# GpSimd's half of a convolution waits for VectorE's rotation of the queries

## The chip, the cores and the metric

The kernel runs on one core of a Trainium2 chip: TensorE (PE) for matrix products, VectorE (DVE), ScalarE (ACT) and GpSimd (POOL) for the element work, SyncE (SP) for issuing most transfers. The metric is the device time of one execution in microseconds, the median of several runs.

## The reference

One sequence of 256 positions, width 1024, goes through two decoder layers in float32. What matters here is the even layer's mixer. One projection of the normed input gives the columns of two mixers side by side:

```
u = rmsnorm(h, mix_norm) @ w_in
q, k, v, qi, ki, wi, xg, xr = _split(u, ...)
q = partial_rope(q); k = partial_rope(k); qi = partial_rope(qi); ki = partial_rope(ki)
o_a = dsa_mixer(q, k, v, qi, ki, wi)        # indexer scores, top 64 keys, softmax attention
o_b = rglru_mixer(xg, xr, ...)              # xc = width-4 causal convolution of xr, two gates from xc, scan, GeLU
h = h + concatenate([o_a, o_b]) @ w_out
```

`partial_rope` rotates the first 16 of each head's 64 columns. In `rglru_mixer` both gates are sigmoids of products with the convolved `xc`, so no gate can start before the whole convolution is done.

## The kernel before, in words

Each engine runs a program written out by hand, in order; semaphores tie the programs together. The weights come in panels of 1 MB; ACT rounds each half panel into `whi` (`splits`, L705) and DVE forms the rest `wlo` (`splits`, L1237); PE then makes three products per tile (L1935 to L1937).

The stretch in question is the even layer's mixer. PE projects the chunks `ki_wi`, `kv_qi`, `xr`, `q`, `xg`. ACT evacuates them into `u`. The `xr` columns are turned by PE and stored by ACT as `xrT` (L783), the width-512 channels in 4 blocks of 128 partitions; the semaphore `lt_sb` reaches 2 when both halves of the sequence are there.

The convolution `xc` of these 4 blocks is shared out: DVE does blocks 0 and 1 (`CONV_DVE = 2`; L1413 and L1416, 8 operations of 256 columns) and raises `conv_done`; POOL does blocks 2 and 3 (L666 and L668, 8 operations of 512 columns, each waiting for the one before it through `step`) and raises `conv_pool`.

DVE's program in this stretch is: first top-64 search; halves 1 and 2 of the `xg` weights (`splits`, 2 operations); the rotation of the queries (`rope(U_Q, HEADS)`, L1325 to L1330, 12 small operations), which raises `roped` to 2; half 3 of the `xg` weights; its share of the convolution; the scores of the second block of queries (L1350 to L1358) and half of their top-64 search; the masked logits of block 0 (`masked(0)`, `masked(1)`, L1384 and L1386); the rest of the search; `masked(2)`.

PE's program is: first panel of `xg`; `turn_q`, which waits for `roped` at 2 and transposes the rotated queries (L1990); second panel of `xg`; the logits of block 0 (L2057); `gates_of_recurrence` (L2039), which waits for `conv_done` and `conv_pool`; transposes of `xg` (L1995); then the transposes of the probabilities (L2069) and the logits of block 1 (L2057). ACT in between applies the sigmoids to the gates (L837), then the exponentials of the logits (`exps(0)`, `exps(1)`, L814), then stores the turned `xg` (L783), on which the logits of block 1 wait.

The lines that tie PE to the two halves of the convolution:

```
pe.wait_ge(conv_done, 1)
pe.wait_ge(conv_pool, 1)
```

After its 8 operations POOL issues the loads of the norm gains (L676), the first of them for the feed-forward norm.

Of the kernel before, what the change touches and what calls it, by code (L numbers as in the profile page):

```python
# [264 lines left out]
def build(nc, w, x, p, const, small, out):  # L265
# [151 lines left out]
    def par(name, **dims):  # L417
        v = sml[:, SMALL[name][0]:SMALL[name][1]]
        return v.rearrange("p (a b) -> p a b", **dims) if dims else v
# [10 lines left out]
    with ctx:  # L430
        ps = ctx.enter_context(nc.psum_tensor("ps", [P, 8, 512], F32))

        def sem(name):
            return ctx.enter_context(nc.semaphore(name))
# [16 lines left out]
        roped = sem("roped")  # L451
# [48 lines left out]
        def expert_in(laps, at, n):  # L500
# [4 lines left out]
            return raw_in[(starts["experts"] + q) % RAW], (laps + ((starts["experts"] + q) // RAW + 1)) * 16  # L505

        offsets = np.cumsum([0] + [n * P * width for _, _, n, _, width in panels[:starts["experts"]]]).tolist()
        after = panels[starts["experts"] + NE * NEXP:]
        offsets += np.cumsum([offsets.pop()] + [n * P * width for _, _, n, _, width in after]).tolist()

        def panel_dram(i):

            _, _, n, _, width = panels[i]
            at = offsets[i if i < starts["experts"] else i - NE * NEXP]
            return w["panels"][at:at + n * P * width].rearrange("(p k c) -> p k c", p=P, c=width)
# [102 lines left out]
        @block.gpsimd  # L618
        def _(pool):
            steps = [0]  # L620

            def step(ins):

                steps[0] += 1
                ins.then_inc(pool_seq, 1)
                pool.wait_ge(pool_seq, steps[0])

            def unit_inputs(i):

                hs = slice(i * HPU, (i + 1) * HPU)  # L630

                def by_head(ap):
                    return ap.rearrange("p (h d) -> p h d", h=HPU)

                def spread(ap):
                    return ap.unsqueeze(2).to_broadcast([P, HPU, HD])

                if i % 2 == 0:
                    pool.wait_ge(bk_sb, i // 2 + 2)
                if i == 0:  # L640
                    pool.wait_ge(cum_exp, 1)
                if i >= 2:
                    pool.wait_ge(y_ps, i - 1)
                for c in range(NT):
                    ins = pool.tensor_tensor(by_head(xdt[:, i % 2, c, :]), by_head(xt[:, c, i * UW:(i + 1) * UW]),
                                             spread(dts[:, 0, c, hs]), ALU.mult)
                ins.then_inc(xdt_done, 1)
                pool.wait_ge(xdt_done, 2 * i + 1)
                pool.tensor_tensor(by_head(xtl[:, i % 2, :]), by_head(xdt[:, i % 2, 0, :]), spread(dec[:, 0, hs]),
                                   ALU.mult).then_inc(xdt_done, 1)  # L650
                if i == 0:
                    pool.wait_ge(cb_ps, 1)
                elif i >= 2:
                    pool.wait_ge(y_sb, i - 1)
                for c in range(NT):
                    ins = pool.tensor_tensor(by_head(dx[:, i % 2, c, :]), by_head(xt[:, c, i * UW:(i + 1) * UW]),
                                             spread(par("d_skip")[:, hs]), ALU.mult)
                ins.then_inc(dx_done, 1)


            pool.wait_ge(lt_sb, 2)
            ks = slice(CONV_DVE, LRU_K)
            shape = [P, LRU_K - CONV_DVE, SEQ]
            for j in (3, 0, 1, 2):
                wj = par("lru_w", a=LRU_K)[:, ks, j:j + 1].to_broadcast(shape)
                step(pool.tensor_tensor((xc if j == 3 else gi)[:, ks, :], xrT[:, ks, j:j + SEQ], wj, ALU.mult))  # L666
                add = gi[:, ks, :] if j != 3 else par("lru_b")[:, ks].unsqueeze(2).to_broadcast(shape)
                ins = pool.tensor_tensor(xc[:, ks, :], xc[:, ks, :], add, ALU.add)  # L668
                if j != 2:
                    step(ins)  # L670
            ins.then_inc(conv_pool, 1)

            for n, name in enumerate(("e_ffn_norm", "e_ple_gate_norm", "o_mix_norm", "o_moe_norm", "o_ple_gate_norm",
                                      "final_norm")):
                pool.wait_ge(hg_ready, 4 * (n + 1))
                pool.dma_start(gain[:, :], w[name].partition_broadcast(P)).then_inc(gain_in, 16)  # L676
                if name == "o_mix_norm":
                    pool.wait_ge(cv_raw, 6)
                    pool.dma_start(gn[:, :], w["o_gnorm"].partition_broadcast(P)).then_inc(gn_in, 16)
                if name == "o_moe_norm":  # L680
                    for i in range(UNITS):
                        unit_inputs(i)
# [1884 lines left out]
```

## Time and profile before

| what | value |
|---|---|
| runs of the kernel before | 1603.37, 1608.51, 1611.54 us; median 1608.51 |
| profiled execution | 1606.09 us, of which the span from first to last instruction is 1604.3 us |
| PE busy | 1492.9 us, 93% of the span |
| DVE busy | 935.0 us, 58% |
| ACT busy | 792.9 us, 49% |
| POOL busy | 49.9 us, 3%, 59 instructions |
| mean granted TensorE clock | 0.962 |

Times inside the trace count from the start of the span. The granted clock is a share of full speed: 1.0 is 2.4 GHz and 0.5 is 1.2 GHz. A busy share is an average over the whole span; the change touches only a stretch of some 30 us near 80 us.

### The profile page before, as it was taken

To read this page: it belongs to the slowest core of one execution; us is meant where nothing else is said; L and a number is where in the kernel's file an instruction comes from. 1 tells how busy PE (TensorE), PEld (TensorE's weight loads), DVE (VectorE), ACT (ScalarE), POOL (GpSimd) and SP (SyncE) were. 2 spreads that over 40 slices of the span, in tenths; PEclk is the share of its full clock that TensorE was granted. 3 is DMA by queue.
4 is the path that set the end of the run, shared out by engine and by line. 5 is a ranking of instruction groups with operands and counts; after the bars stand their busy time and mean duration, and the time that the engine had idled before them with its cause. 6 is when DMAs were issued, how large, how long until landed. Compare 5 with 4: busy or idle time off the path is not lost.

```text
span 1604.3 us, 19011 instructions
## 1 busy us (share of the span) xinstructions
PE 1492.9 (93%) x6960; PEld 1090.2 (68%) x6960; DVE 935.0 (58%) x1147; ACT 792.9 (49%) x961; POOL 49.9 (3%) x59
## 2 busy tenths in 40 slices
PE   6879999999999998879999899999999999999976
PEld 6767878887788887758863588634788435886335
DVE  5786544445759876569940399610898205995015
ACT  4474444443657655457830387501777104774014
POOL 0100000000000250000000000000000000000000
PEclk7978999999989998889999999999999999999998
DMA  7322545554354521099989999999999899999981
GB/s 288 131 92 86 208 164 184 184 175 147 140 184 157 199 77 53 18 420 420 366 337 421 420 420 420 388 375 420 420 420 421 357 420 420 420 419 411 421 370 40
DMA packets 66655, 458.63 MB, mean 286 GB/s; under 512 B 9216, under 2 KB 9728, under 8 KB 11904
## 3 DMA queue, kind: packets, MB, share of 16 engines
q1 hardware_dynamic: 64592, 451.33, 70.2%
q0 software_dynamic: 1008, 4.19, 0.8%
q10 hardware_dynamic: 960, 1.82, 0.3%
q8 instruction: 62, 1.02, 0.3%
q14 instruction: 33, 0.27, 0.0%
HBM read 456.26 MB, written 1.05 MB: 285 GB/s over the span
## 4 chain that ended last, share of the span: by engine, by line
PE 82%; DMA 7%; DVE 6%; ACT 4%; issue 2%; SPq 0%; DVEq 0%; ACTq 0%
PE ps L1935 20%; PE ps L1937 20%; PE ps L1936 20%; PE ps L2438 11%; DMA raw<-in_experts_dram 4%; PE ps L2462 4%; DMA in_aT_lo<-in_experts_dram 2%; PE ps L2143 1%; DVE wlo L1237 1%; PE ps L1917 1%; DMA raw<-in_panels_dram 1%; ACT whi L1092 1%; PE ps L2371 0%; PE ps L2299 0%; DVE cv L1580 0%
## 5 line engine op out<-in xcount | busy, mean ns | idle before, releaser
L1237 DVE TENSOR_TENSOR wlo<-raw,whi 128x1024 fp32r<-128x1024 f32 (+2 forms) x192 | 227.7, 1205 | 175.5 <-ACT whi L705 174.5
L705 ACT ACTIVATE whi<-raw 128x1024 fp32r<-128x1024 f32 (+2 forms) x192 | 194.6, 1026 | 206.9 <-PE ps L1937 192.7
L1796 DVE TENSOR_TENSOR wlo<-raw,whi 128x1024 fp32r<-128x1024 f32 x192 | 228.4, 1222 | 58.5 <-ACT whi L1092 53.6
L1092 ACT ACTIVATE whi<-raw 128x1024 fp32r<-128x1024 f32 x192 | 199.7, 1058 | 59.8 <-PE ps L1937 37.5
L1935 PE MATMUL ps<-whi,xe_hi 128*128 128x512 f32 x448 | 177.6, 396 | 9.3 <-DVE wlo L1796 7.0
L1937 PE MATMUL ps<-whi,xe_lo 128*128 128x512 f32 x448 | 176.0, 393 | 0.0
L1936 PE MATMUL ps<-wlo,xe_hi 128*128 128x512 f32 x448 | 175.8, 392 | 0.0
L1935 PE MATMUL ps<-whi,xT_hi 128*128 128x512 f32 (+2 forms) x352 | 141.8, 403 | 8.1 <-DVE xT_lo L1448 2.8
L1936 PE MATMUL ps<-wlo,xT_hi 128*128 128x512 f32 (+2 forms) x352 | 139.4, 396 | 0.0
L1937 PE MATMUL ps<-whi,xT_lo 128*128 128x512 f32 (+2 forms) x352 | 139.4, 396 | 0.0
L1841 DVE TENSOR_TENSOR act_e<-sg_e,ps 128x512 f32<-128x512 f32 (+1 forms) x16 | 9.9, 622 | 220.6 <-PE ps L2438 220.6
L1935 PEld LDWEIGHTS ps<-whi,xe_hi 128*128 128x128 f32 x448 | 85.1, 190 | 31.6 <-DVE wlo L1796 11.6
L1935 PE MATMUL ps<-whi,hn_hi 128*128 128x512 f32 x256 | 102.1, 399 | 2.6 <-issue 2.4
L2438 PE MATMUL ps<-raw,xT_pair 128*64 128x512 f32 (+1 forms) x576 | 101.1, 499 | 3.3 <-DMA raw<-in_experts_dram 3.3
L1937 PE MATMUL ps<-whi,hn_lo 128*128 128x512 f32 x256 | 101.7, 397 | 0.0
L1936 PE MATMUL ps<-wlo,hn_hi 128*128 128x512 f32 x256 | 101.6, 397 | 0.0
L1937 PEld LDWEIGHTS ps<-whi,xe_lo 128*128 128x128 f32 x448 | 84.9, 189 | 18.1
L1936 PEld LDWEIGHTS ps<-wlo,xe_hi 128*128 128x128 f32 x448 | 85.2, 190 | 17.2
L1935 PE MATMUL ps<-whi,ae_hi 128*128 128x512 f32 x224 | 90.5, 404 | 0.0
L1937 PE MATMUL ps<-whi,ae_lo 128*128 128x512 f32 x224 | 88.3, 394 | 0.0
L1936 PE MATMUL ps<-wlo,ae_hi 128*128 128x512 f32 x224 | 88.3, 394 | 0.0
L1166 ACT ACTIVATE sg_e<-ps 128x512 f32<-128x512 f32 (+1 forms) x16 | 8.7, 544 | 160.8 <-PE ps L2438 160.8
(414 smaller groups left out, 2679.8 us busy)
## 6 DMA issues: line engine op xcount, KB each, us to landing
raw<-in_experts_dram SPq DMA_DIRECT2D x168, 1024.0 KB, 16.9
raw<-in_panels_dram SPq DMA_DIRECT2D x90, 1024.0 KB, 4.8
in_end<-in_experts_dram SPq DMA_DIRECT2D x28, 1024.0 KB, 16.9
in_xT_lo<-in_experts_dram SPq DMA_DIRECT2D x28, 1024.0 KB, 16.6
in_act<-in_experts_dram SPq DMA_DIRECT2D x28, 1024.0 KB, 17.0
hn<-in_experts_dram SPq DMA_DIRECT2D x28, 1024.0 KB, 17.3
in_pT<-in_experts_dram SPq DMA_DIRECT2D x28, 1024.0 KB, 16.5
in_aT_lo<-in_experts_dram SPq DMA_DIRECT2D x28, 1024.0 KB, 16.9
```

What stands on the lines that cost most here:

```text
L705: a.activation(whi[:, q % SPL, 0:n, 0:width], raw[:, ring(starts, i) % RAW, k:k + n, 0:width], ACT.Copy).then_inc(hi_done, 1)
L1092: a.activation(whi[:, q % SPL, :, :], panel[:, k:k + HK, :], ACT.Copy).then_inc(s.hi_done, 1)
L1237: v.tensor_tensor(wlo[:, q % SPL, 0:n, 0:width], raw[:, ring(starts, i) % RAW, k:k + n, 0:width], whi[:, q % SPL, 0:n, 0:width], ALU.subtr ...
L1796: v.tensor_tensor(wlo[:, q % SPL, :, :], panel[:, k:k + HK, :], whi[:, q % SPL, :, :], ALU.subtract).then_inc(s.lo_done, 1)
L1841: v.tensor_tensor(act_e[:, k % 2, 0:width], sg_e[:, k % 2, 0:width], ps[:, 1, 0:width], ALU.mult).then_inc(pair.prod, 1)
L1917: ins = pe.transpose(ps[:, bank(g), n * P:(n + 1) * P], src, ident)
L1935: pe.matmul(out_ap, lh, rh, start=first, stop=False)
L1936: pe.matmul(out_ap, lh, rl, start=False, stop=False)
L1937: return pe.matmul(out_ap, ll, rh, start=False, stop=last)
L2143: ins = pe.transpose(ps[:, bank, k * P:(k + 1) * P], (act[:, j % 2, t] if nt == 2 else act_e[:, j % 2])[:, k * P:(k + 1) * P], ident)
L2438: ins = pe.matmul(out[rows, 0:width], xT_pair[:, KS * half + ks, :], block, start=(half == 0 and ks == 0), stop=(half == 1 and ks == KS - 1))
L2462: ins = pe.matmul(ps[rows, 2, :], x, blocks[n][:, ks, :], start=(j == 0 and ks == 0), stop=(j == FCH - 1 and ks == KS - 1))
```

## The change

One wait is added on POOL, ahead of its first operation of the convolution. Beside `xrT` being stored, POOL now waits until `roped` is 2, which DVE raises with its last operation on the queries.

```diff
             pool.wait_ge(lt_sb, 2)
+            pool.wait_ge(roped, 2)
             ks = slice(CONV_DVE, LRU_K)
             shape = [P, LRU_K - CONV_DVE, SEQ]
             for j in (3, 0, 1, 2):
```

No instruction changes its place on any engine. On POOL, at the start of the convolution, the program before had these rows (`xc` is the convolved tile, `xrT` its input, `gi` a scratch tile, `sml` the small parameters; the brackets are the semaphores waited for):

```order
L666 ISA
L666 TENSOR_TENSOR xc<-xrT,sml 128x512 [waits lt_sb]
L668 TENSOR_TENSOR xc<-xc,sml 128x512 [waits pool_seq]
L666 TENSOR_TENSOR gi<-xrT,sml 128x512 [waits pool_seq]
L668 TENSOR_TENSOR xc<-xc,gi 128x512 [waits pool_seq]
```

In the change POOL has the same rows at the same place, one line number on:

```order
L667 ISA
L667 TENSOR_TENSOR xc<-xrT,sml 128x512 [waits roped,lt_sb]
L669 TENSOR_TENSOR xc<-xc,sml 128x512 [waits pool_seq]
L667 TENSOR_TENSOR gi<-xrT,sml 128x512 [waits pool_seq]
L669 TENSOR_TENSOR xc<-xc,gi 128x512 [waits pool_seq]
```

Only the first operation's wait differs. On DVE, in the change, the end of the rotation and what is queued behind it (`u` holds the queries, `wlo` the weights' rest, L1414 and L1417 are DVE's share of the convolution):

```order
L1330 TENSOR_TENSOR u<-rot 128x8x8 [waits dve_seq]
L1331 TENSOR_TENSOR u<-rot 128x8x8
L1238 TENSOR_TENSOR wlo<-raw,whi 128x1024 [waits hi_done]
L1414 TENSOR_SCALAR xc<-xrT,sml 128x256 [waits lt_sb]
L1414 TENSOR_SCALAR xc<-xrT,sml 128x256
L1417 SCALAR_TENSOR_TENSOR xc<-xrT,sml,xc 128x256 [waits dve_seq]
L1417 SCALAR_TENSOR_TENSOR xc<-xrT,sml,xc 128x256
```

These rows stand as before, apart from the line number. The second of them raises `roped`, so that POOL's first operation now follows it in time, and everything below it on DVE can meet POOL's operations.

## Rows read from the trace of the kernel before

**Rows 1.** The profile page, part 4: the chain that ended last, by engine.

```profile
PE 82%; DMA 7%; DVE 6%; ACT 4%; issue 2%; SPq 0%; DVEq 0%; ACTq 0%
```

**Rows 2.** Timeline of PE: start us, us, what, idle before with its releaser.

```profile
75.54 0.39 PE L1937 MATMUL ps<-whi,xT_lo 128*128 128x512 f32 x1
...
82.05 1.97 PE L1990 MATMUL ps<-cst,u 128*128 128x128 f32 x8 [6.12 <-DVE u L1330]
...
91.76 3.62 PE L2039 MATMUL ps<-xc,bd 128*128 128x256 f32 x16
...
100.09 1.09 PE L2069 MATMUL ps<-cst,probs 128*128 128x128 f32 x4 [3.84 <-ACT probs L814]
...
102.50 5.29 PE L2057 MATMUL ps<-kqT,qT 128*128 128x256 f32 x16
```

**Rows 3.** Timeline of POOL, the convolution and the load behind it.

```profile
71.82 1.94 POOL L666 TENSOR_TENSOR xc<-xrT,sml 128x512 f32<-128x512 f32 x1 [71.36 <-ACT xrT L783]
73.84 1.90 POOL L668 TENSOR_TENSOR xc<-xc,sml 128x512 f32<-128x512 f32 x1
75.82 1.04 POOL L666 TENSOR_TENSOR gi<-xrT,sml 128x512 f32<-128x512 f32 x1
...
81.86 1.28 POOL L668 TENSOR_TENSOR xc<-xc,gi 128x512 f32<-128x512 f32 x1
83.08 0.72 POOL L676 DMA_DIRECT2D gain<-in_e_ffn_norm_dram  x1
```

**Rows 4.** Timeline of DVE over the same stretch.

```profile
71.64 3.21 DVE L1237 TENSOR_TENSOR wlo<-raw,whi 128x1024 fp32r<-128x1024 f32 x2
74.77 1.06 DVE L1325 TENSOR_TENSOR rot<-u,cst 128x64 f32<-128x64 f32 x1
75.75 0.21 DVE L1326 TENSOR_TENSOR rot<-u,cst 128x64 f32<-128x64 f32 x1
75.88 1.06 DVE L1327 TENSOR_TENSOR rot<-u,cst 128x64 f32<-128x64 f32 x1
...
81.92 2.30 DVE L1237 TENSOR_TENSOR wlo<-raw,whi 128x1024 fp32r<-128x1024 f32 x1
84.14 0.73 DVE L1413 TENSOR_SCALAR xc<-xrT,sml 128x256 f32<-128x256 f32 x2
84.90 2.71 DVE L1416 SCALAR_TENSOR_TENSOR xc<-xrT,sml,xc 128x256 f32<-128x256 f32 x6
...
94.46 0.69 DVE L1386 TENSOR_REDUCE nmax<-probs 128x4 f32<-128x512 f32 x1
...
106.15 1.23 DVE L1384 SCALAR_TENSOR_TENSOR probs<-ps,keep 128x1024 f32<-128x1024 f32 x1 [4.76 <-PE ps L2057]
```

**Rows 5.** Timeline of DVE with POOL idle: the indexer's rotation, first and last of 12, then splits.

```profile
43.70 0.20 DVE L1325 TENSOR_TENSOR rot<-u,cst 128x40 f32<-128x40 f32 x1 [1.65 <-ACT u L739]
...
45.29 0.19 DVE L1330 TENSOR_TENSOR u<-rot 128x40 f32<-128x40 f32 x1
...
48.20 4.73 DVE L1237 TENSOR_TENSOR wlo<-raw,whi 128x1024 fp32r<-128x1024 f32 x4
```

**Rows 6.** One line each: duration ns min/median/max, first and last start, forms; POOL at work.

```profile
L1633 DVE TENSOR_TENSOR xt<-xt,yt x8: 424/425/673, 569.2 to 613.3; 128x256 f32<-128x256 f32 x8
L1630 DVE TENSOR_TENSOR xt<-dx,ps x8: 686/688/689, 568.5 to 612.6; 128x512 f32<-128x512 f32 x8
```

**Rows 7.** Stretches: length, PE, PEld, DVE, ACT, POOL busy, granted clock, DMA share, GB/s.

```profile
82.00:84.00 2.00, 1.95 (x9) 1.95 (x10) 2.00 (x1) 0.60 (x1) 1.80 (x2) 0.50 0.00 0
92.00:95.40 3.40, 3.40 (x18) 2.97 (x17) 3.23 (x9) 3.24 (x6) 0.00 (x0) 1.00 0.00 0
102.50:108.00 5.50, 5.50 (x21) 4.64 (x21) 1.81 (x2) 3.73 (x9) 0.00 (x0) 0.71 0.00 0
```

**Rows 8.** Timeline of ACT: the second gate's sigmoids, then the first exponentials.

```profile
95.42 1.57 ACT L837 ACTIVATE gi<-ps,sml 128x256 f32<-128x256 f32 x4
...
98.30 0.40 ACT L814 ACTIVATE probs<-probs,nmax 128x128 f32<-128x128 f32 x1
```

## The prediction

> **What bounds the kernel now.** I read the page's chain first: PE carries 82% of it, DVE 6% [rows 1]. A convolution on POOL can therefore only matter where PE stands still. So I went to PE's timeline around POOL's only work before 500 us. There PE finishes the first panel of `xg` at 75.93 (75.54 + 0.39) and stands 6.12 us until the rotated queries arrive [rows 2]. The next thing to read is why DVE's rotation is late. Side by side, the timelines of POOL and DVE [rows 3, 4] show a lockstep: the rotation's first operation begins at 74.77 and ends at 75.83, just behind the end of POOL's operation (73.84 + 1.90 = 75.74); the next takes 0.21 in the gap between two POOL operations; the third again takes 1.06, until POOL's next one is over. With POOL idle the same kind of operation, 40 columns instead of 64, takes 0.19 to 0.20 [rows 5]. So the rotation is held up by POOL, and PE by the rotation.
>
> Behind it the chain runs: `xg` panel, logits, gates on PE (91.76 to 95.38) [rows 2], sigmoids on ACT (95.42 to 96.99), exponentials from 98.30 [rows 8], transposes and logits of block 1 on PE [rows 2], then `masked(2)` on DVE at 106.15, for which DVE had been idle 4.76 us [rows 4]. DVE's own search was done at 101.39, so there DVE has slack.
>
> **The change, step by step.** It adds one wait and removes nothing.
>
> Step 1, the rotation without POOL. The two splits from 71.64 took 3.21; with POOL idle four take 4.73, so 1.18 each [rows 4, 5]. Two take 2.36 and end at 74.0 instead of 74.85. The indexer's 12 operations took 45.29 + 0.19 - 43.70 = 1.78; the wider ones take at most 0.02 more each (0.21 against 0.19), so about 2.0. The rotation then ends at 76.0; before, PE was released by it at 82.05. That is 6.0 us earlier, and PE, ready at 75.93, hardly waits.
>
> Step 2, PE up to the gates. From `turn_q` to the gates PE took 91.76 - 82.05 = 9.71, in part at a granted clock of 0.50 [rows 2, 7]. It now has no gap before `turn_q`, so I allow 8.3 to 9.7 (the transposes at half their 1.97, and some products); it is ready for the gates between 84.3 and 85.8. The weights' half 3 is split by then (step 3).
>
> Step 3, POOL moves into DVE's convolution. POOL starts at 76.1, when DVE has already begun the split of half 3, which needs no wait from the rotation: 76.0 to about 77.1. POOL's first operation waits for that, as its operation of 71.82 did, whose 1.94 contain the split before it. Own time of POOL's work: the first two took about 0.9 each once the splits were out of the way, with 0.08 between operations; the other six took 81.86 + 1.28 - 75.82 = 7.32 with rotation pieces in six gaps, of some 0.13 each (75.88 - 75.75). Together 2 x 0.98 + 7.32 - 0.78 = 8.5 us [rows 3, 4].
>
> Now it meets DVE's share of the convolution: 2 operations in 0.73 and 6 in 2.71, some 0.43 each [rows 4]. The trace of before never shows these two forms beside POOL. The bounds: they aren't touched (0), or each waits for a POOL operation in turn. The nearest rows are two-input operations from SBUF, which are held: the rotation, and L1633, which takes 424 to 673 ns for one shape where POOL is at work, while L1630 with an input from PSUM stays within 3 ns [rows 6]. I take turn by turn: the order at the first two splits was split, POOL, split, POOL. So seven of DVE's operations lie between POOL's eight, each 0.43 less the 0.08 that the gap holds anyway: 7 x 0.35 = 2.45. POOL ends at 77.1 + 8.5 + 2.45 = 88.05, DVE's eighth at 88.5. Before, POOL ended at 83.14 and DVE at 87.61. The gates thus wait for both, until 88.5: 3.3 us earlier than before, not 6.0. DVE leaves the convolution 0.9 us later.
>
> The Trainium skill, "SBUF — State Buffer", section "Who interferes with whom", says that DVE and GpSimd share one port pair as an exclusive lock that is held for a whole instruction, taken by DVE operations with two SBUF inputs (against a GpSimd operation that reads SBUF) and by two-port modes such as a float32 `tensor_scalar`. The trace agrees for the two-input case (1.06 against 0.20); no run here shows the other forms yet. By that rule both forms of DVE's convolution are held and the sum is the one above; without it the gates would start near 85.8 and the sum be 6 us.
>
> Step 4, the gates. PE stands from 84.3 to 85.8 until 88.5: 2.7 to 4.2 us idle. Before, 3.62 us of gates ran at clock 1.00. After the idle 3.84 us before 100.09 the sixteen logits records of the same shape took 5.29, in a stretch of mean clock 0.71 [rows 2, 7]. Ends: 3.62 if the clock stays, 7.24 if it is 0.50 throughout. The nearest row is 5.29, and I take it: gates end at 93.8 instead of 95.38, **1.6 us earlier**.
>
> Step 5, what is late next. The sigmoids and exponentials follow the gates, so exponentials start at 96.7 instead of 98.30. They also need the row maxima of `masked(0)`, ready at 94.46 + 0.69 = 95.15 before, 0.9 later now: 96.05. That is no bound in the middle case; with gates at full clock it would be, and limit the gain to 2.25 instead of 3.3. With 7.24 us of gates the end would be 95.74, a loss of 0.4. DVE's search then ends at 102.3, before `masked(2)` can start (104.5). From there the 1.6 us are carried to the end, since the steps behind wait for one another.
>
> Queued behind POOL's convolution is only the load of the gain (83.08 before, 88 now) [rows 3]. PE and DVE need it for the feed-forward norm, tens of microseconds on: cost nothing. No transfer on SP is moved past anything. The wait itself is one semaphore that is met 0.1 us after the rotation.
>
> Sum: -6.0 (rotation) + 2.7 (gates wait for the convolution) + 1.7 (gates at a lower clock) = -1.6. The profiled execution took 1606.09 (span 1604.3); the change would make it 1604.5. It lay 2.4 under the median of the runs, 1608.51, from which I forecast **1606.9 us**. The bounds of steps 4 and 5 alone are 1606.3 to 1608.9.
>
> **The rivals.** A: DVE's convolution isn't held by POOL. Then it ends at 77.1 + 3.44 = 80.5, POOL at 85.6, gates run from 85.8 with little idle ahead of them at 3.62: end 89.4, 6.0 us earlier, and DVE is 7 us ahead. Time 1602.5. For it: only rotation and splits were seen held; against it: both inputs of these operations lie in SBUF too.
>
> B, slower: the gates get slow on PE. POOL's work takes 9.3 (its rotation pieces not taken off), each DVE operation adds its full 0.43, so the convolution ends at 77.1 + 9.3 + 8 x 0.43 = 89.8, and PE, idle for 4 to 5.5 us, runs all gates at 0.50: 97.1 against 95.38, 1.7 slower, 1610.2. It decides from the point where the gates end past 95.4. For it: the stretch behind the 6.12 us gap was at 0.50; against it: the like row with 5.29.
>
> C: the rotation isn't sped up at all, since something else slows it. Then POOL works from 83.1, the convolution ends 11.4 later at 94.5, the gates at 99.8: 4.4 slower, 1612.9. The lockstep with POOL's ends speaks against it.
>
> D: the gain is made in this stretch but eaten later, by a transfer that comes at its own time (DMA has 7% of the chain): 1608.5.
>
> **Chances.** Forecast 0.65, A 0.15, B 0.10, C 0.03, D 0.07. What a measurement can tell from no change is about 0.5%, 8 us, as the three runs already lie 8.2 apart; every case lies inside that. With this scatter: faster 0.07 (mostly A), same 0.89, slower 0.04 (B and C). For the range I take the cases from A to B, 1602.5 to 1610.2, and a little over 1 us of the scatter: **1601 to 1611.5**.
>
> **What would show it.** Right: rotation operations all near 0.2 and PE's gap before `turn_q` under 0.5; POOL from about 76 or 77 to 88, DVE's convolution operations near 1.2 us instead of 0.4 to 0.48; PE waiting some 3 us for the convolution ahead of the gates, released by POOL or DVE; gates of 5 us; `masked(2)` 1 to 2 us earlier. Step 3 is wrong if DVE's convolution keeps its 0.48 and ends near 81; step 4 if the gates take 3.6 or 7; step 5 if DVE isn't idle before `masked(2)`. The forecast as a whole would be wrong by more than the range if a clock change or a transfer far from this stretch moved with it.

## The result and the profile after

The change made the kernel a little faster: 1601.16 us (median of 10 runs, 1599.87 to 1604.88) against 1604.46 us for the kernel before (10 runs, 1603.37 to 1611.54). The ratio is **0.9976 [0.9966, 0.9987]**, that is 3.9 us less [2.1, 5.5] (the two medians differ by 3.3). A second measurement, with other runs of both (told below), gave 0.9984 [0.9975, 0.9993], 2.6 us less [1.1, 4.0]. The forecast was 1.6 us less: the right sign and the right chain of events, but too small. It lies outside the first interval and inside the second. As a time the forecast was 1606.9 us, 5.7 too long; 4.0 of these are its base, the 1608.51 of three runs, where ten runs give 1604.46. So that the measured time still falls inside the stated range, 0.2 us above its lower end, says little for the mechanism.

The profiled execution of the change took 1600.56 us (span 1598.7) against 1606.09 (span 1604.3). Not all of these 5.5 us belong to the change. The two splits behind the first search, where the traces begin to differ by what the change does, start at 70.89 instead of 71.64, and no instruction ahead of them was touched: over the profiles of this study that start lies between 70.38 and 71.81. All comparisons of traces below are therefore taken **from the start of these two splits**, called the mark.

The page's chain by engine reads as before [rows 1]:

```profile
PE 82%; DMA 7%; DVE 6%; ACT 4%; issue 2%; SPq 0%; DVEq 0%; ACTq 0%
```

So a share of the whole says nothing about this change. The timeline of DVE in the kernel after answers to [rows 4]:

```profile
70.89 2.36 DVE L1238 TENSOR_TENSOR wlo<-raw,whi 128x1024 fp32r<-128x1024 f32 x2
73.17 0.22 DVE L1326 TENSOR_TENSOR rot<-u,cst 128x64 f32<-128x64 f32 x1
...
75.03 0.22 DVE L1331 TENSOR_TENSOR u<-rot 128x64 f32<-128x64 f32 x1
75.17 1.22 DVE L1238 TENSOR_TENSOR wlo<-raw,whi 128x1024 fp32r<-128x1024 f32 x1
76.30 2.26 DVE L1414 TENSOR_SCALAR xc<-xrT,sml 128x256 f32<-128x256 f32 x2
78.60 7.83 DVE L1417 SCALAR_TENSOR_TENSOR xc<-xrT,sml,xc 128x256 f32<-128x256 f32 x6
...
103.10 1.23 DVE L1385 SCALAR_TENSOR_TENSOR probs<-ps,keep 128x1024 f32<-128x1024 f32 x1 [2.90 <-PE ps L2058]
```

The rotation is 12 operations in 2.08 us (73.17 to 75.25), each 0.22 or 0.23; none is held any more. The price stands two rows further: DVE's convolution takes 2.26 + 7.83 instead of 0.73 + 2.71. POOL's timeline, which answers to [rows 3], begins when the rotation ends:

```profile
75.41 1.88 POOL L667 TENSOR_TENSOR xc<-xrT,sml 128x512 f32<-128x512 f32 x1 [74.95 <-DVE u L1331]
77.37 1.04 POOL L669 TENSOR_TENSOR xc<-xc,sml 128x512 f32<-128x512 f32 x1
78.49 1.04 POOL L667 TENSOR_TENSOR gi<-xrT,sml 128x512 f32<-128x512 f32 x1
...
81.05 1.11 POOL L667 TENSOR_TENSOR gi<-xrT,sml 128x512 f32<-128x512 f32 x1
...
83.65 1.10 POOL L667 TENSOR_TENSOR gi<-xrT,sml 128x512 f32<-128x512 f32 x1
84.83 1.32 POOL L669 TENSOR_TENSOR xc<-xc,gi 128x512 f32<-128x512 f32 x1
```

And PE's timeline, which answers to [rows 2]:

```profile
75.31 1.09 PE L1991 MATMUL ps<-cst,u 128*128 128x128 f32 x8
...
86.72 5.38 PE L2040 MATMUL ps<-xc,bd 128*128 128x256 f32 x16 [3.03 <-DVE xc L1417]
...
96.81 0.63 PE L2070 MATMUL ps<-cst,probs 128*128 128x128 f32 x4 [3.85 <-ACT probs L815]
...
99.23 6.16 PE L2058 MATMUL ps<-kqT,qT 128*128 128x256 f32 x16
```

The gap of 6.12 us ahead of the transposes of the queries is gone. In its place PE stands 3.03 us ahead of the gates, released by DVE's convolution. The chain of the kernel after shows the same: it now runs through the convolution and from there to `masked(2)` (DVE, L1385).

```profile
76.39 2.19 DVE xc L1414 x2
...
83.89 2.56 DVE xc L1417 x2
86.44 0.28 issue
86.72 5.39 PE ps L2040 x16
...
95.02 1.31 ACT probs L815 x7
...
99.38 3.64 PE ps L2058 x8
...
103.10 1.24 DVE probs L1385
```

From the mark, the steps of four profiled executions stand as follows (us; each is a start or an end in the timeline less the start of the two splits; for the kernel before 91.76 - 71.64 = 20.12, for the one after 86.72 - 70.89 = 15.83). The load of the third norm's gain (the second that POOL issues, 154 to 158 us into the program; "third gain load" below) is the last row compared; "slow products" counts the output projection's products whose records take 0.60 to 0.80 us, where the others take 0.39 to 0.53.

```
                          before   again    after   again
rotation ends              10.35   10.36     4.36    4.36
POOL's convolution ends    11.50   11.50    15.26   15.24
DVE's convolution ends     15.97   15.97    15.54   15.53
gates start                20.12   20.26    15.83   15.78
gates, length               3.62    3.62     5.38    5.38
exponentials start         26.66   26.80    24.13   24.08
logits of block 1, length   5.29    5.36     6.16    6.35
masked(2) starts           34.51   34.73    32.21   32.15
slow products                  12      12        8       9
third gain load            86.34   86.59    83.16   83.31
```

The gates start 4.3 us earlier, `masked(2)` 2.3, the third gain load 3.2 us. The forecast had 3.3, 1.6 and 1.6.

### The profile page after: what moved, and what is told of

Its sections match the earlier page's. It is cut to its first block, busy times and chain, and to the rows that moved or that the text cites. A ratio compares the mean times of both kernels' runs of the same rounds, so it can differ in the third digit from the quotient of the medians.

```text
span 1598.7 us, 19012 instructions
## 1 busy us (share of the span) xinstructions
PE 1492.1 (93%) x6960; PEld 1089.9 (68%) x6960; DVE 934.6 (58%) x1147; ACT 794.0 (50%) x961; POOL 49.3 (3%) x59
## 4 chain that ended last, share of the span: by engine, by line
PE 82%; DMA 7%; DVE 6%; ACT 4%; issue 2%; SPq 0%; DVEq 0%; ACTq 0%
PE ps L1936 20%; PE ps L1938 20%; PE ps L1937 20%; PE ps L2439 11%; DMA raw<-in_experts_dram 4%; PE ps L2463 4%; DMA in_aT_lo<-in_experts_dram 2%; PE ps L2144 1%; DVE wlo L1238 1%; PE ps L1918 1%; PE ps L2300 1%; DMA raw<-in_panels_dram 1%; DVE xc L1417 0%; ACT whi L1093 0%; PE ps L2372 0%
```

## The experiments

The kernel before against itself first, to see what a ratio of 1 looks like here. 

> The kernel before, unchanged, as a second sample of its trace. Lock theory (the wait takes POOL out of the rotation, and all of the gain is made between 71 and 130 us): time within 0.1% of the kernel before; the rotation again about 7.2 us long, PE's gap ahead of the transposed queries about 6.1 us, gates from about 91 to 95. Rival, clock theory (much of the 3.3 us between the two kernels is granted clock that differs from execution to execution, in the first 62 us, in the output projection behind 127 us and in the experts): the start of the second search's splits at 71.64 moves by some 0.7 us, the output projection's slow stretch of 5.3 us changes by 1 us or more, and the experts' part by 1 to 2 us, with nothing changed in the program.

Measured: 1.0001 [0.9993, 1.0010], 1604.88 us. And the change once more. 

> The change, unchanged, as a second sample. In the first profiles the stretch from the splits behind the first search to the load of the third gain took 83.2 us against 86.3 and 86.6 in two executions of before; of these 3.3 us, 2.3 lie ahead of the logits of block 1 and 0.9 in the output projection, where 8 products instead of 12 ran at the lower clock. Theory that both are the change's: stretch again within 0.3 of 83.2, 8 slow products, time 0.15 to 0.25% below before. Rival, the output projection's part is chance: 12 slow products here, stretch 84.1, time 0.1 to 0.2% below.

Measured: 0.9984 [0.9975, 0.9993], 1601.81 us, with the trace of the first profile to within 0.2 us in each step (the table above). The intervals of this section are of the size of the effects, so the traces carry most of the argument.

**All of the convolution on DVE.** The change with POOL's part moved to DVE, no operation left on POOL there:

```diff
-CONV_DVE = 2
+CONV_DVE = 4
...
-            pool.wait_ge(lt_sb, 2)
-            pool.wait_ge(roped, 2)
-            ks = slice(CONV_DVE, LRU_K)
...
-                pe.wait_ge(conv_pool, 1)
```

> DVE does all four blocks of the convolution, POOL none. Lock theory: nothing holds the rotation (about 2.1 us) or the convolution; 16 operations at 0.43 make 6.9 us, so the convolution ends near 83.3 instead of 86.4, PE reaches the gates near 83.7 with hardly a gap and runs them in 3.6 instead of 5.4; row maxima come 3.1 earlier, exponentials start 4.1 earlier than in the change; together 4 us below the change, 7 below before (about 0.45%). Rival, POOL's half of the work is worth its conflict: 16 operations on DVE without POOL take as long as 8 beside it (10 us), and the time is that of the change within 1 us or slower.

Measured: 0.9962 [0.9951, 0.9974], 1598.92 us. DVE's timeline of this kernel (mark at 71.63):

```profile
77.04 1.38 DVE L1402 TENSOR_SCALAR xc<-xrT,sml 128x256 f32<-128x256 f32 x4
78.45 5.09 DVE L1405 SCALAR_TENSOR_TENSOR xc<-xrT,sml,xc 128x256 f32<-128x256 f32 x12
...
99.20 1.22 DVE L1373 SCALAR_TENSOR_TENSOR probs<-ps,keep 128x1024 f32<-128x1024 f32 x1 [1.88 <-PE ps L2045]
```

Sixteen operations take 6.50 us alone; beside POOL eight of the same took 10.1. And PE's gates, with no gap ahead of them, at 84.22 - 71.63 = 12.59:

```profile
84.22 3.62 PE L2027 MATMUL ps<-xc,bd 128*128 128x256 f32 x16
```

POOL's half of the convolution costs more than it takes off DVE, as soon as the two run at the same time.

**POOL after half the rotation.** DVE signals after the sixth of its 12 operations, and POOL waits for that:

```diff
-            pool.wait_ge(roped, 2)
+            pool.wait_ge(conv_pool, 1)
...
+                    if t == 0 and half is not None:
+                        ins.then_inc(half, 1)
+                        v.wait_ge(half, 1)
...
-                pe.wait_ge(conv_pool, 1)
+                pe.wait_ge(conv_pool, 2)
```

> As the change, but POOL starts after the first of the rotation's two halves. Lock theory: six rotation operations at 0.2 and six beside POOL, a rotation of about 5 us; PE's gap ahead of the queries about 3 us; POOL starts 1 us earlier and the convolution ends 0.5 to 1 us earlier than in the change, at about the time when PE gets to the gates, so the gates start within 1 us of the change's and with little gap before them, run at full clock in 3.6 to 4.5 us: time between 1 us below and 1 us above the change. Rival, the time follows PE's gap ahead of the queries alone: half of the gain is lost, 1.7 us above the change.

Measured: 0.9983 [0.9974, 0.9991], 1601.84 us, as the change. DVE's second half of the rotation is held again:

```profile
74.14 1.10 DVE L1327 TENSOR_TENSOR rot<-u,cst 128x64 f32<-128x64 f32 x1
75.17 0.21 DVE L1328 TENSOR_TENSOR rot<-u,cst 128x64 f32<-128x64 f32 x1
...
76.39 1.08 DVE L1330 TENSOR_TENSOR u<-rot 128x64 f32<-128x64 f32 x1
```

PE shows that the wait only moves:

```profile
77.67 1.09 PE L1994 MATMUL ps<-cst,u 128*128 128x128 f32 x8 [2.68 <-DVE u L1331]
...
87.01 3.69 PE L2043 MATMUL ps<-xc,bd 128*128 128x256 f32 x16 [1.00 <-DVE xc L1420]
```

2.68 us come back ahead of the queries, 2.0 go ahead of the gates, and the gates keep their 3.69. With only 1.00 us of idle time ahead of them the gates hardly slow down, and `masked(2)` starts 30.86 after the mark, 1.3 earlier than in the change, although part of the gap at the queries is back. So the time follows where POOL meets DVE, not the gap at the queries alone.

**POOL after DVE's convolution.** The kernel before, with the wait on another semaphore, so that DVE's rotation and its convolution both run without POOL:

```diff
             pool.wait_ge(lt_sb, 2)
+            pool.wait_ge(conv_done, 1)
```

> POOL waits until DVE has done its own share of the convolution. Lock theory: rotation 2.1 us, DVE's 8 operations at their 0.40 to 0.48 (3.4 us, end near 79.8 instead of 86.4), POOL's eight from 80 to 88 beside the scores and the search; of these only the five score operations are held (to about 1.1 us each), the search's maxima and replacements keep their 0.43 and 0.41; gates wait for POOL until 88, 1.3 later than in the change, and start after a gap of 4.5 us at a lower clock: 1 to 2 us above the change, 1.5 to 2.5 below before. Rival, any DVE work is held beside POOL: the search's operations too take about 1.1 us, row maxima come 3 us or more later than in the change, and the time is that of before or worse.

Measured: 1.0003 [0.9994, 1.0011], 1605.44 us: no gain, where one was expected. DVE is freed just as the theory had it, but POOL is later than thought. POOL's timeline (DVE's convolution ended at 80.20):

```profile
80.35 1.04 POOL L667 TENSOR_TENSOR xc<-xrT,sml 128x512 f32<-128x512 f32 x1 [79.89 <-DVE xc L1417]
...
82.65 1.10 POOL L667 TENSOR_TENSOR gi<-xrT,sml 128x512 f32<-128x512 f32 x1
...
85.23 1.04 POOL L667 TENSOR_TENSOR gi<-xrT,sml 128x512 f32<-128x512 f32 x1
86.35 1.26 POOL L669 TENSOR_TENSOR xc<-xc,gi 128x512 f32<-128x512 f32 x1
87.69 1.04 POOL L667 TENSOR_TENSOR gi<-xrT,sml 128x512 f32<-128x512 f32 x1
88.81 1.26 POOL L669 TENSOR_TENSOR xc<-xc,gi 128x512 f32<-128x512 f32 x1
```

DVE beside it, in the same kernel:

```profile
80.50 3.53 DVE L1353 SCALAR_TENSOR_TENSOR score<-relu,wi,score 128x256 f32<-128x256 f32 x3
...
86.32 0.43 DVE L1366 MAX8 top<-work 128x8 f32<-128x256 f32 x1
...
86.86 0.41 DVE L1367 MATCH_REPLACE8 work<-top,work 128x256 f32<-128x256 f32 x1
```

This one kernel gives POOL's price with and without a conflict. From 85.34 to 89.27 DVE does only the search's one-input operations, which keep the 0.43 and 0.41 that they have elsewhere; there a pair of POOL's operations takes 87.69 - 85.23 = 2.46. The pair beside two held operations of DVE takes 85.23 - 82.65 = 2.58. A held operation of this length (0.45 us alone, 2.72 for six in this kernel) thus costs POOL 0.06 us, while it costs DVE most of POOL's operation (the three in L1353 take 1.18 each, against 0.51 in the kernel after, where POOL is done by then: 1.52 for three). The eight operations take 90.07 - 80.35 = 9.72, and PE, released by POOL, pays for them: the gates start 1.2 us earlier than in the kernel before (18.92 after the mark), but take 5.92 and end 1.1 us later.

```profile
90.22 5.92 PE L2040 MATMUL ps<-xc,bd 128*128 128x256 f32 x16 [6.17 <-POOL xc L669]
```

**One block of the convolution on POOL instead of two.** The change with half the work on POOL:

```diff
-CONV_DVE = 2
+CONV_DVE = 3
```

> The change with three blocks on DVE and one on POOL: 12 operations on DVE, 8 of 256 columns on POOL. Corrected lock theory (one DVE operation fits into each turn of POOL and costs POOL next to nothing, a turn lasts as long as POOL's operation alone): POOL's operations of this size take about 0.6 to 0.75 a turn, eight turns 5.5 to 6 us, DVE's last four then 0.43 each: convolution 7.2 to 7.8 us, as long as on DVE alone (6.4 there), time within 1 us of that version. As the prediction sized it (each DVE operation adds 0.35 to POOL's time): 8.5 to 9.5 us, 2 us above that version.

Measured: 0.9979 [0.9970, 0.9988], 1601.07 us. The convolution ends 13.42 after the mark, between the change (15.54) and the kernel with none on POOL (11.91), and took 8.0 us, a little over what was expected; the time did not come within 1 us of that kernel's. Twelve operations alone would take 12/16 of 6.50, 4.9 us. Halving POOL's work so leaves some 3 of the 6.7 us that the conflict costs in the change (10.1 less the 3.47 that the same eight operations take alone in the kernel before).

**PE kept busy ahead of the gates.** The change with 20 transposes of a constant in the gap, their results overwritten:

```diff
+                for k in range(20):
+                    pe.transpose(ps[:, 2, (k % 4) * P:(k % 4 + 1) * P], ident, ident)
                 pe.wait_ge(conv_done, 1)
```

> The change, with 20 transposes that nothing reads ahead of the gates, in PE's wait for the convolution. Lock and clock theory: the gates start when they did (86.7) but take 3.6 instead of 5.4; the exponentials are then bound by the row maxima (94.0) instead of the gates (95.0), so about 1.0 us below the change. Rival, the gates' 5.4 come from something else than PE's idle time ahead of them (their operands, DVE or ACT at work): 5.4 again, and the time that of the change or above it.

Measured: 0.9982 [0.9973, 0.9991], 1602.28 us, not faster than the change beside it (0.9984). On PE the gates did come back to full speed (mark at 71.74):

```profile
84.33 2.35 PE L2037 MATMUL ps<-cst 128*128 128x128 f32 x20
87.34 3.72 PE L2042 MATMUL ps<-xc,bd 128*128 128x256 f32 x16 [0.66 <-DVE xc L1417]
```

The exponentials began at 23.11, 1.0 earlier, and were bound by the row maxima (ACT's row at 94.85 waited 0.88 for `nmax`), the second limit that the prediction named for gates at full clock. `masked(2)` was 1.1 earlier. But the output projection had 12 slow products again instead of 8, and at the third gain load 83.05 stood against 83.16: the gain was gone again there. That the fill caused this is not shown, as the number of slow products differs between executions (below).

**The same kind of fill in other places.** Two kernels put fills into the kernel with the convolution on DVE, two put one ahead of the output projection alone. First DVE's convolution with 20 transposes ahead of those of block 0's probabilities, in the gap in which the exponentials run:

```diff
             pe.wait_ge(gate_sb, 2)
+            for k in range(20):
+                pe.transpose(ps[:, 2, (k % 4) * P:(k % 4 + 1) * P], ident, ident)
             turn_probs(0)
```

> All of the convolution on DVE, and 20 transposes that nothing reads on PE ahead of the transposes of the probabilities, where it stood 4.2 us. Clock theory: the logits of block 1 take 3.6 to 4.2 instead of 5.6, masked(2) starts 1.4 to 1.9 us earlier (DVE's search is done at 97.3), time 1.5 us below that version, some 0.5% below before. Rival: DVE or ACT carries the stretch, or the fill delays the transposes: no gain against that version.

Measured: 0.9960 [0.9946, 0.9974], 1597.52 us; the logits of block 1 went from 5.63 to 5.17, not to the 3.6 to 4.2 expected, and no gain over 0.9962 can be told. Then 10 transposes ahead of the output projection, in the change and in the kernel before:

```diff
+            for k in range(10):
+                pe.transpose(ps[:, 2, (k % 4) * P:(k % 4 + 1) * P], ident, ident)
             pe.wait_ge(lru_lo, 1)
```

> The change, with 10 transposes that nothing reads ahead of the output projection, in PE's wait of 2.8 us for the recurrence's result. Theory (the output projection's slow products hang on what PE did just before, and the 0.9 us that the change gained there is clock, not convolution): fewer slow products than 8, some 2 to 6, and the stretch to the third gain's load 0.4 to 1.2 us shorter than the 83.2 and 83.3 of the change. Rival (the clock there follows something else): 8 slow products, stretch 83.2.

> The same ten transposes in the kernel before, where 12 products are slow. Theory: fewer than 12, some 6 to 8, stretch 0.8 to 1.2 us below 86.3 and 86.6; set against the change with the same fill, the difference shrinks from 3.2 towards the 2.3 us that lie ahead of the logits of block 1. Rival: 12 slow products, 86.4, and the difference stays 3.2.

Measured: 0.9973 [0.9961, 0.9985], 1600.62 us, and 0.9996 [0.9986, 1.0006], 1603.74 us. With the fill PE stood 0.69 us instead of 2.83 ahead of the projection in both. In the kernel before every slow product went, the first taking 0.50:

```profile
127.41 0.50 PE L1935 MATMUL ps<-whi,xT_hi 128*128 128x512 f32 x1 [0.69 <-DVE xT_lo L1448]
127.75 0.40 PE L1936 MATMUL ps<-wlo,xT_hi 128*128 128x512 f32 x1
```

In the change they stayed, 11 of them, the first of which is:

```profile
124.32 0.80 PE L1936 MATMUL ps<-whi,xT_hi 128*128 128x512 f32 x1 [0.69 <-DVE xT_lo L1449]
```

Both expectations missed, one on either side. The granted clock from the first product on was 1.00 in the first kernel (127.4 to 132.0) and 0.50 in the second (124.3 to 129.2). So idle time just ahead does not alone decide the clock of this stretch. Last, the fills of both places in the kernel with the whole convolution on DVE. 

> All of the convolution on DVE, with the fill ahead of the probabilities and the fill ahead of the output projection. Theory: 5 to 8 slow products instead of 11, stretch to the third gain's load 78.0 to 78.5 instead of 79.0, time 0.45 to 0.55% below before, the fastest of these kernels. Rival: the second fill changes nothing, 79.0, 0.4%.

Measured: **0.9944 [0.9931, 0.9958]**, 1597.06 us, the fastest of the study and faster than both kernels. From the mark it reaches the third gain load at 78.87, 0.8 us earlier than without fills (79.65), most of which was there in the kernel with the first fill alone (79.01). The output projection kept 12 slow products, where 5 to 8 were expected, so the time came out near its forecast without the reason given for it. What stands out against the change is the convolution on DVE; the fills' own share cannot be told from no change by the intervals.

## Why the prediction was right in kind and wrong in size

**Step 1, the rotation: right.** 2.08 us against the forecast of 2.0, its end 6.0 us earlier, no gap at the queries; rival C (no faster rotation) is out.

**Step 2, PE up to the gates: right.** PE was ready at 83.69 (86.72 - 3.03), 12.8 after the mark; the forecast's 84.3 to 85.8 were 12.7 to 14.2.

**Step 3, POOL in DVE's convolution: right in kind, and here the sum failed.** Both forms are held turn by turn, as forecast: the first takes 1.14 and 1.20 instead of 0.41, and of the second the view of its line (ns, shortest, median, longest) says, before and after:

```profile
L1416 DVE SCALAR_TENSOR_TENSOR xc<-xrT,sml,xc x6: 479/482/485, 84.9 to 87.1; 128x256 f32<-128x256 f32 x6
L1417 DVE SCALAR_TENSOR_TENSOR xc<-xrT,sml,xc x6: 1146/1346/1519, 78.6 to 85.0; 128x256 f32<-128x256 f32 x6
```

Rival A (not held, 1602.5) has a time nearer to the one measured than the forecast has, but only by the base that was too high: its 6.0 us less lie outside both intervals, and these rows refute its mechanism. The two terms of the sum were both off, in opposite directions. "2 x 0.98 + 7.32 - 0.78 = 8.5" was too small for POOL alone: without a conflict three pairs take 3 x 2.46 less the gap of 0.08 behind the last, 7.30, which is the 7.32 of before, so the 0.78 taken off for rotation pieces was wrong; and the first pair, taken as 1.96, took 2.10 from the end of the split (76.39 to 78.49). That is 9.4, not 8.5. "7 x 0.35 = 2.45" for DVE's operations was far too large: the other six of POOL's operations took 7.66 (78.49 to 86.15), so the six that DVE put beside them cost POOL 0.36, again 0.06 each, not 0.35 each. The forecast summed to 10.95; measured are 9.4 + 0.36 = 9.76. The gates' start was 1.0 us earlier than forecast (15.83 against 88.5 - 71.64 = 16.86), and DVE leaves the convolution 0.4 earlier than before, not 0.9 later. This 1.0 us is the part of the shortfall whose cause is shown: it is nearly all of the step from 1.6 to the 2.5 us by which the exponentials start earlier.

What DVE's operations cost POOL depends on their length. Beside rotation pieces of 0.21 us POOL loses nothing (the 7.32 of [rows 3] against 7.30); beside 0.42 it loses 0.06; beside a split, which takes 1.22 alone, it loses 0.87. The last is seen in the kernel with POOL after half the rotation, where the split of half 3 meets POOL's fifth operation (1.04 undisturbed):

```profile
77.54 2.29 DVE L1238 TENSOR_TENSOR wlo<-raw,whi 128x1024 fp32r<-128x1024 f32 x1
...
78.82 1.91 POOL L667 TENSOR_TENSOR gi<-xrT,sml 128x512 f32<-128x512 f32 x1
```

So some 0.35 us of each of DVE's operations cost POOL nothing (1.22 - 0.87, 0.42 - 0.06; an estimate from these rows), where the prediction allowed only the 0.08 of the gap.

The Trainium skill, "SBUF — State Buffer", section "Who interferes with whom", names who is held, and this case's traces agree: operations of DVE with two SBUF inputs and the float32 `tensor_scalar` are held, the search's operations with one input are not (0.43 and 0.41 beside POOL). It also has the one who comes second blocked for the whole instruction. The traces agree for DVE, which loses most of a POOL operation each time, and for POOL beside a split; but an operation that takes DVE 0.42 alone (5.09 / 12) delays POOL by 0.06 only. Which part of a recorded operation holds the other up, the records don't tell. Had the prediction priced POOL's side from its own trace, it had two hints in the rows: the 7.32 of six operations with rotation pieces in every gap [rows 3], and the second operation, 1.90 beside a split, which loses 0.86 against the 1.04 that it takes in the kernel after, some 0.3 less than the split's 1.18.

**Step 4, the gates: right.** 5.38 us after 3.03 idle, against 5.29. The granted clock of the stretch, by the view of stretches (length, busy time of PE, PEld, DVE, ACT and POOL, then the clock), is 0.68, and of the logits behind it 0.58, where the kernel before had 1.00 and 0.71 [rows 7]:

```profile
86.70:92.10 5.40, 5.38 (x18) 4.39 (x19) 4.99 (x15) 1.57 (x4) 0.12 (x1) 0.68 0.32 97
99.20:105.20 6.00, 6.00 (x17) 4.88 (x17) 3.00 (x5) 3.77 (x9) 0.00 (x0) 0.58 0.00 0
```

The fill ahead of the gates confirms the cause of the first: with the gap filled they take 3.72. Rival B's gates at 0.50 throughout did not come. The second number is a term that the prediction didn't have. The logits of block 1 took 0.9 us longer in this profile, 0.2 of it in the first half, for which `masked(2)` waits (it starts 3.87 behind the first of the logits, before 3.65): so 2.5 us at the exponentials became 2.3 at `masked(2)`.

**Step 5, carried to the end: half right.** DVE is idle ahead of `masked(2)` (2.90 us), and the gain load that POOL issues later cost nothing. But "the 1.6 us are carried to the end" took the stretches further on as equally long in both kernels, and they are not: between `masked(2)` and the third gain load the two profiles of the change are another 0.7 to 0.9 us shorter than those of before. Most of it lies in the output projection: a slow product starts 0.43 us behind the one ahead, a fast one 0.23, so 3 or 4 fewer of them are 0.6 to 0.8 us. Behind the third gain load the two profiles of the change are another 1.2 to 1.7 us shorter than those of before, more than the medians bear out (2.6 and 3.9 us in all, where the traces from the mark give 4.4 to 4.9); the experiments didn't follow that part, and the cause stays open. Rival D (the gain eaten later) did not come.

**What stays open** is what sets the length of the slow stretches. They come in kernels with the same instructions ahead and differ all the same: the logits take 4.79 in the change with a fill that comes only later, and 6.16 and 6.35 in the change itself, so that the change lengthens them is not shown. Over all kernels the slow products number 0 to 14. That the 0.7 to 0.9 us behind `masked(2)` come from the change, and not from something else that differs between executions, is therefore not shown either.

A gain at `masked(2)` is shown, but not its exact size. The two kernels with a fill ahead of the output projection alone are the kernel before and the change up to there, and give a third profile of each. Their rows for `masked(2)`, before (mark at 70.38) and change (mark at 71.53):

```profile
106.06 1.22 DVE L1384 SCALAR_TENSOR_TENSOR probs<-ps,keep 128x1024 f32<-128x1024 f32 x1 [5.93 <-PE ps L2057]
102.97 1.22 DVE L1385 SCALAR_TENSOR_TENSOR probs<-ps,keep 128x1024 f32<-128x1024 f32 x1 [2.14 <-PE ps L2058]
```

From the mark the three profiles of before stand at 34.51, 34.73 and 35.68, those of the change at 32.21, 32.15 and 31.44. The closest two are 2.3 us apart, the farthest 4.2. In the latest of before, 8 products behind the gap at the queries were slow, where the first profile has 3.

## What to carry to other kernels

Where DVE and POOL hold each other up, moving POOL's work only moves the wait: ask what DVE does beside it next, and what that releases. Before placing such work, take POOL's price and DVE's from rows of the same pair, with and without the conflict; here POOL's half of a 6.5 us job cost more in waits than it saved, and doing it all on DVE beat every placement on POOL that was tried (third gain load 79.65 after the mark, against 81.24 to 86.85; by the intervals of the times alone the lead over some of them is not clear). A gain of a few microseconds on PE may be enlarged or eaten by the clock in the next stretches, so compare from a point ahead of the change to several points behind it.

## What the hardware showed that was not expected

- The conflict between DVE and POOL has a price that depends on who is short: POOL lost nothing beside DVE's operations of 0.21 us, 0.06 beside 0.42, 0.87 beside 1.22; DVE lost 0.7 to 1.1 us each time beside POOL's operations of 1.0 to 1.4 us.
- Short operations can slip through in twos: in the kernel before, of DVE's 0.21 us rotation pieces one is held for 0.95 to 1.28, and the next follows at 0.21. It is not a rule: with POOL after half the rotation two in a row were held, 1.06 and 1.08.
- The granted clock after a short idle differs between kernels with the same idle: 0.69 us ahead of the output projection left none of its products slow in one kernel (clock 1.00) and 11 in another (0.50).
